# Scan over chunks: the second scan's joining products on the other two quarters of the array, in turns with the first scan's

## The edit

In the levels 1 to 5 the products of scan 1 read one half of the partitions and write the other; X and Y lie crossed, and Z comes back to its own half. The products of both scans are issued in turns. So a step of both scans waits for the inputs of both, and the semaphore of either scan is raised by its last product, at the end of the common group. The flip and all other products stay as they were.

```diff
--- before.py
+++ after.py
@@ -1398,19 +1398,36 @@
                             pe.wait_ge(xt_ready[k], 6 * c)
                         products(of(ps[:, B_BANK[k], 0]), (of(x0[k]), unit)).then_inc(flip_done[k], 1)
 
+                def corners(j, left, right, crossed):
+
+
+                    last = [None, None]
+                    for n in range(N4):
+                        for k in range(2):
+                            for b in range(2):
+                                at, to = (b, b) if k == 0 else ((b, 1 - b) if crossed else (1 - b, b))
+                                last[k] = pe.matmul(half(ps[:, B_BANK[k], j], to)[:, n, :], half(left[k], at)[:, n, :], right(k, n, at), start=True, stop=True)
+                    return last
+
                 def xy_step(c, lev):
 
+                    x = [xt[k][c % 2] for k in range(2)]
                     for k in range(2):
                         pe.wait_ge(xt_ready[k], 6 * c + lev)
+                    corners(0, x, lambda k, n, at: ident(at), True)
+                    for k in range(2):
                         pe.wait_ge(m_ready, 12 * c + 2 * lev + k + 1)
-                        products(of(ps[:, B_BANK[k], 0]), (of(xt[k][c % 2]), unit))
-                        products(of(ps[:, B_BANK[k], 1]), (of(m[k][c % 2][:, lev]), of(xt[k][c % 2]))).then_inc(xy_done[k], 1)
+                    last = corners(1, [m[k][c % 2][:, lev] for k in range(2)], lambda k, n, at: half(x[k], at)[:, n, :], True)
+                    for k in range(2):
+                        last[k].then_inc(xy_done[k], 1)
 
                 def z_step(c, lev):
 
                     for k in range(2):
                         pe.wait_ge(xy_ready[k], STEPS * c + lev)
-                        products(of(ps[:, B_BANK[k], 0]), (of(xy[k][:, 0]), of(xy[k][:, 1]))).then_inc(z_done[k], 1)
+                    last = corners(0, [xy[k][:, 0] for k in range(2)], lambda k, n, at: half(xy[k], at)[:, 1, n, :], False)
+                    for k in range(2):
+                        last[k].then_inc(z_done[k], 1)
 
                 def right_sides(c):
 
```

## The program it belongs to

```python
def _gdn_chunked(q, k, v, beta, g, s0):
    ...
    a_low = jnp.where(strict, jnp.einsum('bnhid,bnhjd->bnhij', kb, k) * decay, 0.0)
    tmat = a_low + jnp.eye(GDN_CHUNK, dtype=F32)
    ...
    sol = lax.linalg.triangular_solve(tmat, rhs, left_side=True, lower=True, unit_diagonal=True)
```

## Baseline

| | |
|---|---|
| time, median of 3 runs | 6395.15 us (6390.36 to 6425.42) |
| the profiled execution | 6389.56 us |
| its span | 6387.8 us |
| TensorE busy | 4558.8 us (71%) |
| VectorE busy | 3920.6 us (61%) |
| GpSimd busy | 3093.4 us (48%) |
| ScalarE busy | 1128.6 us (18%) |

### One profiled run, no edit

The page is one execution under the profiler, slowest core; times in us unless marked ns, Lnnn a source line. Parts: engine busy times, 40 slices in busy tenths (PEclk is TensorE's granted clock), DMA queues, the critical chain, the costliest instruction groups (busy, mean ns, idle before and its releaser), DMA issues. The chain is left out here.

```text
span 6387.8 us, 89439 instructions
## 1 busy us (share of the span) xinstructions
PE 4558.8 (71%) x34588; PEld 2633.2 (41%) x34588; DVE 3920.6 (61%) x7979; ACT 1128.6 (18%) x2641; POOL 3093.4 (48%) x3055
## 2 busy tenths in 40 slices
PE   3886879775576766768666577798975667676666
PEld 2443569643232332424222244467973324242222
DVE  1563534378768686777766446543437878778664
ACT  0232433201011110111010022233320101111010
POOL 0110022106777777777777401101210777777776
PEclk7987989887888898988888888757988889898888
DMA  5654522327999999999999856402222999999998
GB/s 199 235 198 158 201 74 64 122 84 284 367 387 378 389 369 374 373 364 400 362 406 409 338 196 221 140 15 67 61 104 98 367 369 396 368 387 371 394 404 347
DMA packets 570284, 1731.71 MB, mean 271 GB/s; under 512 B 106616, under 2 KB 178856, under 8 KB 565544
## 3 DMA queue, kind: packets, MB, share of 16 engines
q0 software_dynamic: 380160, 1384.97, 56.7%
q1 hardware_dynamic: 159624, 257.07, 11.7%
q10 hardware_dynamic: 30080, 83.96, 3.4%
HBM read 1642.85 MB, written 88.75 MB: 271 GB/s over the span
## 5 line engine op out<-in xcount | busy, mean ns | idle before, releaser
L2298 PE MATMUL pe_ps<-pe_ring,pe_diag 128*128 128x512 f32 x3840 | 2179.9, 714 | 1059.6 <-DMA pe_ring<-in_peer_v,ro_slot 1030.5
L2368 DVE SCALAR_TENSOR_TENSOR pe_ring<-pe_ring,ro_tb 128x1024 f32<-128x1024 f32 x1280 | 1562.4, 1226 | 881.7 <-DMA pe_ring<-in_peer_u,ro_slot 870.3
L1999 POOL DMA_INDIRECT pe_ring<-in_peer_u,ro_slot x1280 | 1380.6, 1079 | 906.0 <-POOLq L2458 516.3
L2298 PEld LDWEIGHTS pe_ps<-pe_ring,pe_diag 128*128 128x128 f32 x3840 | 810.5, 226 | 2385.7 <-issue 2152.4
L1999 POOL DMA_INDIRECT pe_ring<-in_peer_v,ro_slot x1280 | 1389.2, 1085 | 390.3 <-issue 348.8
L894 PE MATMUL pp_ps<-pp_win,pp_uT 128*128 128x439 f32 (+6 forms) x1728 | 617.8, 517 | 41.6 <-ACT pp_uT L963 41.6
L894 PEld LDWEIGHTS pp_ps<-pp_win,pp_uT 128*128 128x128 f32 x1728 | 336.9, 202 | 302.3 <-issue 173.7
L2380 DVE SCALAR_TENSOR_TENSOR pe_y<-pe_ring,pe_wts,pe_y 128x1024 f32<-128x1024 f32 x310 | 397.9, 1284 | 87.2 <-DMA pe_ring<-in_peer_v,ro_slot 79.6
L1321 POOL TENSOR_TENSOR ch_m<-ch_at,ch_joins 128x256 f32<-128x256 f32 x288 | 203.8, 744 | 469.1 <-DVE ch_at L1615 469.1
L2325 ACT ACTIVATE pe_wts<-pe_raw 128x16 f32<-128x16 f32 x80 | 17.3, 216 | 2031.0 <-DVE pe_ring L2368 2031.0
L2335 ACT ACTIVATE pe_diag<-c_ident,pe_wts 128x128 f32<-128x128 f32 x960 | 304.2, 388 | 300.8 <-DVE pe_wts L2386 279.3
(11 more groups left out here) (360 smaller groups left out, 5414.5 us busy)
## 6 DMA issues: line engine op xcount, KB each, us to landing
pp_win<-in_w_in SPq DMA_DIRECT2D x24, 1756.0 KB, 10.8
at_aw<-in_w_ada SPq DMA_DIRECT2D x10, 4096.0 KB, 13.2
gd_dram<-pp_gout POOLq DMA_DIRECT2D x48, 448.0 KB, 7.2
ch_nat<-gd_dram SPq DMA_DIRECT2D x48, 448.0 KB, 4.1
pe_ring<-in_peer_u,ro_slot POOLq DMA_INDIRECT x1280, 6.6
pe_ring<-in_peer_v,ro_slot POOLq DMA_INDIRECT x1280, 6.6
peer_wq<-in_peer_wq ACTq DMA_DIRECT2D x2, 8192.0 KB, 32.7
rw_dram<-pp_out POOLq DMA_DIRECT2D x48, 320.0 KB, 5.9
```

The lines of the kernel that those rows point to most:

```text
L1999: return pool.indirect_dma_start(dst, None, table, bass.IndirectOffsetOnAxis(ap=index, axis=0))
L2298: mm = pe.matmul(ps[:, y_bank(p) + c, :], diag[:, d % DIAGS, :], ring[:, v_at[n] % RING, c * 512:(c + 1) * 512], start=(k == 0), stop=(k = ...
L2368: v.scalar_tensor_tensor(row, row, 1.0, tb[p % 2][:], ALU.mult, ALU.mult, accum_out=raw[p % 2][:, k:k + 1]).then_inc(dots_done, 1)
```

## Expected

TensorE was taken to bound the chunk stages; likeliest savings of about 1.7 us per chunk over 24 chunks made 40 us, less a few in chunks without filler, giving 6358 us, range 6325 to 6480.

## Measured

Slower: a run takes 0.62% more time than it did.

The changed kernel is slower. 32 runs have a median of 6445.47 us (6421.34 to 6459.48), the kernel before beside them 6404.09 us (6375.81 to 6448.9); the ratio is 1.0062, with a 95% interval of 1.005 to 1.0075.

A forecast was written before the change was run, and what follows sets the result against it.

The forecast's parts named there:

- TensorE bounds the stage: In the two chunk stages TensorE sets the pace, busy 338.5 of 365 us and 308.8 of 315 us.
- The overlap: Scan 1 on the other two quarters cuts a level from 2.79 to 1.39 us, up to 7.0 us per chunk.
- The common waits: At each level's joining, two copies (0.60 us each) and two subtractions (0.42 us each) run in sequence while TensorE waits.
- the net gain per chunk: Levels 1 to 5: 4.2 us saved, less 1.2 idle and 0.3 lost, leaves 2.7 us at full overlap.
- the small loss of levels 4 and 5: Almost without filler, these levels go from 6.8 us to 2.79 + 4.3 = 7.1 us per chunk.
- a lower overlap: In the chunk stages, somewhat less than full overlap is likeliest, gaining about 1.7 us per chunk instead of 2.7.
- The way to slower: Row-sharing quarters don't overlap: 29 ns pace stays, waits cost 4.3 us per chunk, 6495 us; slower by over 0.5% 0.28.

## Review

### Why the prediction was wrong

Forecast were 6358 us and a gain of about 40 us; measured were 6445 us and a loss of 41 us. The stated range went up to 6480 us and so holds the measured time, but by luck: its upper part stood for quarters of the array that don't overlap, and they do.

The changed stage runs twice, once a layer; each of these two passages takes 12 chunks. In each chunk TensorE joins blocks of a triangular inverse in five levels, with 96 product records a level; in levels 1 to 3 other products stand between the steps as filler, in levels 4 and 5 hardly any. A record is one of the two that each fp32 product leaves.

- **TensorE bounds the stage: right.** It was busy for 357.4 of the 365.3 us of the first passage.
- **The overlap: right, and near full in the crossed groups.** The forecast took somewhat less than full overlap. Groups of 32 records start 0.49 us apart where 16 records took 0.46 us. At full overlap that would be worth up to 7.0 us a chunk, 83 us a passage (480 records x 12 chunks x 14.5 ns).
- **The common waits: right in kind, priced somewhat too high.** Both scans now finish together, so two copies and two subtractions stand in a row while TensorE waits. The forecast had 5.5 us of such waits a chunk (1.2 us in levels 1 to 3, 4.3 us in levels 4 and 5), counted from the start of the last record. Measured were 43.0 us of idle time in a passage of 12 chunks, 3.6 us a chunk over some 4 waits, counted from the end of the last record, 0.2 us later; counted as in the forecast that is about 4.5 us.
- **The step that failed: the net gain per chunk, "4.2 - 1.2 - 0.3 = 2.7 us", which set the overlap of levels 1 to 3 against those waits and the small loss of levels 4 and 5, and knew nothing else.** Two terms were missing. The first is the supply of TensorE's instructions. They come in blocks of 16 KB, close to 128 weight loads with as many products, at least 3.3 us apart. At 29 ns a record a block lasted 3.7 us and hid its successor; at 15 ns (32 records in 0.49 us) it lasts 1.9 us and doesn't. TensorE's idle time that no other engine ended rose from 1.8 to 28.3 us in the first passage, in 42 waits that all end where a new block begins. The prediction had said that a 14 ns pace shows in no row, and took 1.0 us a chunk off for a lower overlap; a limit on instructions was not among its terms. The second is the clock, put at nothing: the new idle time of levels 4 and 5 was followed by half clock, 56.6 us of the first passage, where it was 4.2 us.
- **The way to slower: wrong mechanism.** It supposed that quarters which share rows don't overlap. They do, at 32 records in 0.49 us.

The first passage by terms: TensorE's busy time fell by 46 us (357.4 to 311.8), its idle time grew by 66 us, 40 us of it as waits for copies and subtractions (43.0 - 3.2) and 26 us as waits for instructions (28.3 - 1.8). That makes the 20.6 us by which the passage grew. Of the 83 us that full overlap would save, 37 us are therefore missing in the busy time. They were not measured one by one; two estimates can account for them: 74 more waits, each with the 0.2 us of a record that runs out before it, make about 15 us, and 52 us more at half clock make up to 26 us.

The main cause of the measured outcome is that the saved array time is eaten by three costs in interplay, none of which bounded the kernel before: the common waits, the blocks of instructions and the half clock. Runs show it. With the common waits taken out where nothing fills them (levels 4 and 5 in the old form, which also brings most of the clock back: 6.7 and 15.7 us at half clock) the two passages were still 4.3 and 8.7 us longer than before, with 30.8 us of waits for instructions in the first. With 168 of the 962 records of a chunk taken out of both kernels, at the same array columns, the change cost 1.0 and 7.9 us instead of 20.6 and 19.9. With both, it gained 27.2 and 15.6 us, and the kernel took 0.9895 of the time before (0.9863 to 0.9927); only 0.3 points of that were there without the change (0.9966 with the fewer records alone). The kernels with fewer records leave out true values of the result, so they show where the time went and are no faster version of the kernel. The share of the half clock by itself stays open: with the idle time filled by unread products it fell to 16.0 and 6.5 us a passage, but those products took time of their own and brought more instructions, and the kernel took 1.0094.

### What to carry to other kernels

Before packing small products on more quarters of the array, count instructions: here TensorE got no more than about 128 weight loads and as many products in some 3.4 us, so products of 64 columns (128 records in 3.7 us) were already within a tenth of that limit. What helped here was fewer, wider products together with the packing, not the packing alone. An engine that is busy all the time because two chains take turns on it pays for finishing both at once: their followers on other engines line up behind one another, and where nothing filled the gap the clock fell too. When several small costs replace one bound, take out two of them together as well as one by one; here each alone brought the kernel only back to about the time before, and both together 1% below it.

### What the runs showed of the hardware

- All four 64x64 quarters of the array work at once, also where two share rows and two share output partitions: 32 records in 0.49 us, against 16 in 0.46 us on two. The Trainium skill (TensorEngine Tiling (Array Packing), Tiling Modes) says that four such tiles run independently; the trace agrees.
- Blocks of TensorE's instructions never came closer than 3.27 us, and a stalled TensorE went on 1.2 to 1.6 us after the block had landed. The packet of the next block started only 1.1 to 1.7 us after such a wait had ended.
- The waits of 0.8 to 1.3 us at levels 4 and 5 of the changed kernel were followed by the half clock in 9 of the 12 chunks of either passage (56.6 and 56.5 us in all, 4.2 and 5.5 before).
- A product of 32 columns costs about what one of 64 costs, 28 to 29 ns a record on two quarters.
